# Leaving out waits that the same engine has already been through, on all engines

**Profiler page.** One profiled execution on the slowest core, in us unless ns is written; L12 is line 12 of the kernel. 1 busy time (PEld: TensorE's weight loads), 2 busy tenths in 40 slices (PEclk: granted clock), 3 DMA queues, 4 the chain that ended last, 5 costly groups with the idle time before them and its releaser, 6 DMA issues.

```text
span 1934.6 us, 44898 instructions; the slowest of 8 cores (1915.7 to 1934.6 us)
## 1 busy us (share of the span) xinstructions
PE 1807.0 (93%) x12882; PEld 1065.4 (55%) x12882; DVE 1282.7 (66%) x3234; ACT 1060.8 (55%) x2350; POOL 171.5 (9%) x270
## 2 busy tenths in 40 slices
PE   4999998998999999999999998999999899999998
PEld 3556554443445555655665665666655565665554
DVE  4442357877975777775687776687765777765444
ACT  5531146542245776755766766666755676564332
POOL 1001000000000100011110100100001000011110
PEclk9999998999998999999999999999999999999999
DMA  9955484355478543645643635634548465277554
GB/s 226 209 134 96 69 211 103 85 108 105 104 160 236 143 96 84 137 96 147 141 86 75 116 77 127 149 72 102 97 94 174 75 127 107 69 141 141 88 99 120
DMA packets 90642, 233.35 MB, mean 121 GB/s; under 512 B 8660, under 2 KB 30472, under 8 KB 89192
## 3 DMA queue, kind: packets, MB, share of 16 engines
q0 software_dynamic: 48048, 137.56, 40.9%
q1 hardware_dynamic: 42360, 92.93, 15.0%
HBM read 313.41 MB, written 45.65 MB: 186 GB/s over the span
## 4 chain that ended last, share of the span: by engine, by line
PE 72%; DVE 12%; ACT 6%; issue 5%; DMA 4%; DVEq 1%; ACTq 0%; SPq 0%
PE ps L1012 19%; PE ps L991 17%; PE ps L998 16%; PE ps L960 8%; PE ps L1191 4%; PE ps L966 2%; DMA sb_xr<-xin 2%; DVE sb_sg L1614 1%; DVE sb_scal L1614 1%; DVE sb_scal L1880 1%; DMA sb_wout<-sC 1%; DVE ps L1614 1%; DVE sb_actb L1614 1%; DVE sb_xr L1669 1%; PE ps L1165 1%
## 5 line engine op out<-in xcount | busy, mean ns | idle before, releaser
L991 PE MATMUL ps<-sb_hT,sb_ring 128*128 128x320 bf16 (+5 forms) x2640 | 474.3, 323 | 19.1 <-DVE sb_sg L1614 9.8
L998 PE MATMUL ps<-sb_hT,sb_ring 128*128 128x320 bf16 (+5 forms) x2640 | 469.5, 321 | 7.5 <-DVE sb_sg L1614 5.9
L1012 PE MATMUL ps<-sb_ring,sb_actb 128*128 128x512 bf16 x1892 | 435.8, 382 | 14.4 <-DVE sb_actb L1614 8.8
L991 PEld LDWEIGHTS ps<-sb_hT,sb_ring 128*128 128x128 bf16 x2640 | 252.8, 99 | 172.4 <-issue 31.4
L998 PEld LDWEIGHTS ps<-sb_hT,sb_ring 128*128 128x128 bf16 x2640 | 253.5, 98 | 158.2 <-issue 13.5
L1347 ACT ACTIVATE sb_sg<-ps 128x320 f32<-128x320 f32 (+5 forms) x276 | 132.7, 481 | 314.2 <-PE ps L991 239.4
L1012 PEld LDWEIGHTS ps<-sb_ring,sb_actb 128*128 128x128 bf16 x1892 | 180.4, 98 | 222.8 <-issue 27.9
L1669 DVE SCALAR_TENSOR_TENSOR sb_xr<-ps,sb_xr 128x512 f32<-128x512 f32 x344 | 230.9, 687 | 92.5 <-PE ps L1012 89.2
L1614 DVE TENSOR_TENSOR sb_actb<-sb_sg,ps 128x320 bf16<-128x320 f32 (+4 forms) x330 | 176.8, 537 | 119.8 <-PE ps L998 83.9
L1614 DVE TENSOR_TENSOR sb_sg<-sb_sg,ps 128x320 f32<-128x320 f32 (+5 forms) x276 | 148.2, 538 | 127.9 <-ACT sb_sg L1351 122.5
L960 PE MATMUL ps<-sb_win,sb_mix 128*128 128x512 bf16 (+1 forms) x1024 | 224.2, 365 | 5.4 <-DVE sb_mix L1614 3.7
(11 more groups left out here) (283 smaller groups left out, 2031.6 us busy)
## 6 DMA issues: line engine op xcount, KB each, us to landing
sb_ring<-wgu POOLq DMA_DIRECT2D x110, 512.0 KB, 7.3
sb_ring<-wd POOLq DMA_DIRECT2D x55, 512.0 KB, 8.5
sb_ring<-wgux POOLq DMA_DIRECT2D x44, 512.0 KB, 6.8
y<-sb_xr SPq DMA_DIRECT2D x43, 512.0 KB, 6.6
sb_mix<-win SPq DMA_DIRECT2D x8, 1426.0 KB, 15.0
sb_xr<-xin SPq DMA_DIRECT2D x22, 512.0 KB, 15.9
sb_ring<-wdx POOLq DMA_DIRECT2D x22, 512.0 KB, 6.6
x<-sb_xm SPq DMA_DIRECT2D x14, 512.0 KB, 3.0
```

Source lines behind the costliest of these rows:

```text
L991: m = e.matmul(ps[:, 0:w], wgu(p, j)[:, 0, dc, :], hTv(p)[:, dc, t0:t0 + w], start=dc == 0, stop=dc == 7)
L998: m = e.matmul(ps[:, 0:w], wgu(p, j)[:, 1, dc, :], hTv(p)[:, dc, t0:t0 + w], start=dc == 0, stop=dc == 7)
L1012: m = e.matmul(ps[0:nt, :], actv[:, jl, i * 128:i * 128 + nt], wd(p, gi, jl)[:, half * 512:(half + 1) * 512], start=jl == 0, stop=jl == nj ...
```

**Starting point.**

| | before |
|---|---|
| median time | 1933.82 us |
| the profiled execution's own time | 1936.13 us |
| its span, slowest core | 1934.6 us (cores 1915.7 to 1934.6) |
| granted TensorE clock, that core | 0.985 of full speed |
| TensorE matmuls busy | 1807.0 us, 93% |
| VectorE busy | 1282.7 us, 66% |
| ScalarE busy | 1060.8 us, 55% |
| GpSimd busy | 171.5 us, 9% |
| instructions of the program in the span | 44898 |

**Computes.**

```python
x = x + 0.5 * swiglu(rms_norm(x, n1), gate1, up1, down1)      # d 1024, d_ff 2816
proj = rms_norm(x, nm) @ w_in                                  # 2824 columns
y_m, state = mlstm_mixer(q_m, k_m, v_m, o_m, i_m, f_m, ...)    # 4 heads x 128, chunks of 128, carried state
y_a = swa_banded(q_a, k_a, v_a, sinks)                         # 8 heads x 64, window 128
x = x + concat([y_m, y_a]) @ w_out
x = x + 0.5 * swiglu(rms_norm(x, n2), gate2, up2, down2)
```

**Modification.** Each engine's program gets a record of the highest value that it has waited for on each semaphore. Every wait goes through the record and is written only if it asks for more. This replaces `e.wait_ge` in all waits of SyncE, GpSimd, TensorE, ScalarE and VectorE; the lists of steps, the instructions that do work, the buffers and what raises the semaphores are the same.

```diff
+class Passed:
+    def __init__(self, e):
+        self.e, self.reached = e, {}
+
+    def wait_ge(self, sem, value):
+
+        if value > self.reached.get(sem.name, 0):
+            self.e.wait_ge(sem, value)
+            self.reached[sem.name] = value
...
     @block.tensor
     def _(e):
+        passed = Passed(e)
         held = {}
 
         def take(b, line, *step):
 
             if b in held:
-                e.wait_ge(*held[b][0].at(*held[b][1]))
+                passed.wait_ge(*held[b][0].at(*held[b][1]))
             held[b] = (line, step)
...
     @block.scalar
     def _(e):
+        passed = Passed(e)
         def own():
-            e.wait_ge(*act.now())
+            passed.wait_ge(*act.now())
...
     @block.vector
     def _(e):
+        passed = Passed(e)
         def own():
-            e.wait_ge(*dve.now())
+            passed.wait_ge(*dve.now())
...
             elif k == 'dn':
                 p, gi, i, half = it[1:]
                 xh = xrow(p, i)[:, half * 512:(half + 1) * 512]
                 if gi:
-                    e.wait_ge(*dve.at('acc', p, gi - 1, i, half))
-                e.wait_ge(*pe.at('dn', p, gi, i, half))
+                    passed.wait_ge(*dve.at('acc', p, gi - 1, i, half))
+                passed.wait_ge(*pe.at('dn', p, gi, i, half))
...
             elif k == 'upd':
                 c = it[1]
-                e.wait_ge(*pe.at('upd', c))
-                e.wait_ge(*act.at('ex', c))
+                passed.wait_ge(*pe.at('upd', c))
+                passed.wait_ge(*act.at('ex', c))
                 if c >= FULL:
-                    e.wait_ge(*act.at('CTb', c - 1))
+                    passed.wait_ge(*act.at('CTb', c - 1))
                 own()
```

More of the change, by code:

```diff
@@ L743, in stage @@
                 if fc == 0:
[L745 to L748, removed]
+                    passed.wait_ge(*pe.at('s_OT'))
+                    passed.wait_ge(*act.at('s_yTs'))
+                    passed.wait_ge(*dve.at('s_yTm'))
+                    passed.wait_ge(*d_kv.at(2))
                 if fc >= 3:
-                    e.wait_ge(*act.at('fold', k - 3))
+                    passed.wait_ge(*act.at('fold', k - 3))
                 e.dma_start(out=wst[fc % 3], in_=wout_d[fc * 128:(fc + 1) * 128, :]).then_inc(d_wst[fc % 3].sem, 16)
@@ L878, in _ @@
             elif k == 'xs2':
-                e.wait_ge(*d_xsst.at(1))
-                e.wait_ge(*dve.at('xo', 31, 0))
-                e.wait_ge(*dve.at('xo', 31, 1))
+                passed.wait_ge(*d_xsst.at(1))
+                passed.wait_ge(*dve.at('xo', 31, 0))
+                passed.wait_ge(*dve.at('xo', 31, 1))
                 e.dma_start(out=xs, in_=xs1_d).then_inc(d_xs.sem, 16)
         for s in range(NSLOT):
[L884 to L891, removed]
+            passed.wait_ge(*d_st[s].at(len(range(s, SLOTS, NSLOT))))
+        passed.wait_ge(*d_xsst.at(2))
+        passed.wait_ge(*d_pout.at(5))
+        passed.wait_ge(*d_sstat.at(2))
+        passed.wait_ge(*d_kvold.at(2))
+        passed.wait_ge(*d_kv.at(2))
+        passed.wait_ge(*d_cout[0].at(4))
+        passed.wait_ge(*d_cout[1].at(4))
     @block.gpsimd
     def _(e):
+        passed = Passed(e)
         for it in P.orders['POOL']:
@@ L900, in _ @@
                 if n >= RING:
-                    e.wait_ge(*pe.last(users(n - RING)))
+                    passed.wait_ge(*pe.last(users(n - RING)))
                 if n in AFTER:
-                    e.wait_ge(*d_x[AFTER[n]].at(1))
+                    passed.wait_ge(*d_x[AFTER[n]].at(1))
                 e.dma_start(out=ring[:, n % RING, :], in_=by_pass(p, wgu1_d, wgux_d, wgu2_d)[j]).then_inc(d_w[n % RING].sem, 16)
@@ L929, in _ @@
                 m = it[1]
-                e.wait_ge(*d_rows.at(1))
+                passed.wait_ge(*d_rows.at(1))
                 for q in range(m - NSLOT + 1, m + 1):
-                    e.wait_ge(*d_st[q % NSLOT].at(q // NSLOT + 1))
+                    passed.wait_ge(*d_st[q % NSLOT].at(q // NSLOT + 1))
                 if m < FULL + 2:
-                    e.wait_ge(*dve.at('hn', m - 2))
+                    passed.wait_ge(*dve.at('hn', m - 2))
                 elif m == FULL + 2:
-                    e.wait_ge(*pe.last(('u', 1, 21, t) for t in range(len(tiles(1)))))
+                    passed.wait_ge(*pe.last(('u', 1, 21, t) for t in range(len(tiles(1)))))
                 else:
-                    e.wait_ge(*d_mst[xbuf(m)].at(xuse(m)))
+                    passed.wait_ge(*d_mst[xbuf(m)].at(xuse(m)))
                 e.indirect_dma_start(out=xmb(m), out_offset=None, in_=y_d[0:(m + 1) * 128, :],
@@ L1002, in _ @@
                 nt, nj = rows(p, i), len(GROUPS[gi])
-                e.wait_ge(*dve.last([('mul', p, j, t_) for j in GROUPS[gi] for t_ in range(len(tiles(p))) if i in chunks_of(p, t_)]))
+                passed.wait_ge(*dve.last([('mul', p, j, t_) for j in GROUPS[gi] for t_ in range(len(tiles(p))) if i in chunks_of(p, t_)]))
                 take(b, dve, 'acc', p, gi, i, half)
@@ L1095, in _ @@
                 take(b, dve, 'SwT', c)
-                e.wait_ge(*act.at('kT', c))
-                e.wait_ge(*act.at('qT', c))
+                passed.wait_ge(*act.at('kT', c))
+                passed.wait_ge(*act.at('qT', c))
                 for hd in range(4):
@@ L1111, in _ @@
                 take(b, dve, 'hnum', c)
-                e.wait_ge(*dve.at('SwT', c))
-                e.wait_ge(*dve.at('vaug', c))
+                passed.wait_ge(*dve.at('SwT', c))
+                passed.wait_ge(*dve.at('vaug', c))
                 for hd in range(4):
@@ L1119, in _ @@
                 take(b, dve, 'sm', c)
[L1120 to L1124, removed]
+                passed.wait_ge(*dve.at('SwT', c))
+                passed.wait_ge(*dve.at('wendb', c))
+                passed.wait_ge(*dve.at('nTb', c - 1))
+                passed.wait_ge(*act.at('qT', c))
+                passed.wait_ge(*act.at('kM', c))
                 wendb = SC[c % 2][:, 44:46].bitcast(BF16)
@@ L1142, in _ @@
                 take(b, dve, 'CT', c)
-                e.wait_ge(*dve.at('vw', c))
-                e.wait_ge(*act.at('kM', c))
+                passed.wait_ge(*dve.at('vw', c))
+                passed.wait_ge(*act.at('kM', c))
                 for hd in range(4):
@@ L1151, in _ @@
                 take(b, act, 'P', c, hp)
-                e.wait_ge(*act.at('qaT', c))
-                e.wait_ge(*act.at('kaT', c))
+                passed.wait_ge(*act.at('qaT', c))
+                passed.wait_ge(*act.at('kaT', c))
                 for g_ in range(2):
@@ L1170, in _ @@
                 take(b, dve, 'yba', c, hp)
-                e.wait_ge(*act.at('PT', c, hp))
-                e.wait_ge(*dve.at('va', c))
+                passed.wait_ge(*act.at('PT', c, hp))
+                passed.wait_ge(*dve.at('va', c))
                 for g_ in range(2):
@@ L1264, in _ @@
                 take(b, dve, 's_STs', kv)
-                e.wait_ge(*act.at('s_qsT'))
-                e.wait_ge(*act.at('s_KT', 3))
+                passed.wait_ge(*act.at('s_qsT'))
+                passed.wait_ge(*act.at('s_KT', 3))
                 for r in range(NS):
@@ L1283, in _ @@
                 take(b, act, 's_yTs')
-                e.wait_ge(*act.at('s_PTb'))
-                e.wait_ge(*dve.at('s_PnT'))
-                e.wait_ge(*dve.at('s_Vd', 1))
+                passed.wait_ge(*act.at('s_PTb'))
+                passed.wait_ge(*dve.at('s_PnT'))
+                passed.wait_ge(*dve.at('s_Vd', 1))
                 for r in range(NS):
@@ L1294, in _ @@
                 take(b, dve, 's_xs', 1)
-                e.wait_ge(*act.at('s_yTs'))
-                e.wait_ge(*dve.at('s_yTm'))
-                e.wait_ge(*act.at('fold', 15))
+                passed.wait_ge(*act.at('s_yTs'))
+                passed.wait_ge(*dve.at('s_yTm'))
+                passed.wait_ge(*act.at('fold', 15))
                 for fc in range(8):
@@ L1305, in _ @@
     def _(e):
+        passed = Passed(e)
         def own():
-            e.wait_ge(*act.now())
-        e.wait_ge(*dve.at('consts'))
+            passed.wait_ge(*act.now())
+        passed.wait_ge(*dve.at('consts'))
         for it in P.orders['ACT']:
@@ L1369, in _ @@
                 ss, rt, rs = statS[:, 0:1], statS[:, 1:2], statS[:, 2:3]
-                e.wait_ge(*m_landed(c))
+                passed.wait_ge(*m_landed(c))
                 if c:
-                    e.wait_ge(*pe.at('tp', c - 1))
-                    e.wait_ge(*dve.at('hn', c - 1))
+                    passed.wait_ge(*pe.at('tp', c - 1))
+                    passed.wait_ge(*dve.at('hn', c - 1))
                 else:
-                    e.wait_ge(*dve.at('mixbeg'))
+                    passed.wait_ge(*dve.at('mixbeg'))
                 own()
@@ L1442, in _ @@
                 c = it[1]
-                e.wait_ge(*pe.at('D', c))
+                passed.wait_ge(*pe.at('D', c))
                 if c == FULL:
-                    e.wait_ge(*act.at('fold', 15))
```

(77 more changed lines are left out.)

375 lines of the change are left out of this document (188 added, 187 removed).

**After the run.** The kernel now needs 1.0% less time.

The kernel with the change takes 1915.1 us (median) beside 1934.4 us before. The ratio is 0.9896 with a 95% interval of 0.9860 to 0.9932: 1.0% faster, by 19.3 us. The prediction was 1927 us. In some executions, here one of the four after (1942.3 us), the cores of one die show a lower granted clock and the time is longer; ratios are of the others.

The account below looks back on a forecast made before the run. The prediction took TensorE to bound the kernel, busy for 1807.0 of 1934.6 us. Its one gain, 7 us of "issue" time, gave 1933.8 - 7 = 1927 us, with a range of 1914 to 1937 us.

Parts of the forecast that it names:

- where a met wait costs: On all engines: a met wait is hidden behind queued work; it costs only behind one that held the engine; gain 7 us.
- on TensorE it hardly does: On TensorE, met waits take hardly any time: two groups of eight matmuls follow each other after 1.30 us despite two waits.
- the term for the hand-overs: In the chain's "issue" time, about 97 us: leaving out met waits gains about 7% of it, 7 us.
- a fifth of "issue": Upper case for the chain's "issue" time of 97 us: some 19 us gained if a fifth of it goes.
- within 0.5%: Whole kernel: the outcome that its time changes by no more than 0.5% either way, given a chance of 0.60.
- the clock: On TensorE, filled more densely: clock from 0.985 to 0.975 stretches matmuls 18 us, ending at 1945 us; slower by over 0.5%: 0.08.

**Why the prediction was right or wrong.**

**The main cause.** The 19.3 us come from waits that are already met, but stand behind one that held the engine, or behind work too short to cover them. Each then puts off the next instruction by 55 ns on ScalarE, 69 ns on VectorE and 106 ns on TensorE. Shown by runs: with VectorE's waits left out alone the kernel was faster by 0.73% (0.55 to 0.91), with TensorE's alone by 0.41% (0.27 to 0.54), with ScalarE's alone by 0.17% (0.06 to 0.28), with those of GpSimd and SyncE alone by 0.05%, which can't be told from none, and with all by 1.04%. With all 4895 met waits kept, but written ahead of those that hold, it was still faster by 0.59% (0.39 to 0.80), so at least this part, 57% of the gain, comes from their place and not from their number. Whether the rest is place too is not shown.

**Right: where a met wait costs.** The prediction said that a met wait is hidden while the engine has a queue of work, and what is left is one behind a wait that really held the engine. The records bear it out: on one core only 723 of 4562 met waits on the three computing engines ran in idle time, or 603 if only those count that start when the engine is already idle.

**Wrong: "on TensorE it hardly does".** This was concluded from two groups of eight matmuls of 162 ns each, behind which any wait is hidden. The mixer has groups of four transposes at 55 ns and of matmuls at 25 ns, and there two waits at 106 ns are not: one group started 0.19 us behind the last matmul ahead of it, and 0.03 us without the two waits. The late starts of 20 to 250 ns between groups of matmuls, and those of over 250 ns, beyond the fastest pace of each shape, sum up as follows (mean of cores 1, 5 and 7):

| waits left out on | late starts of 20 to 250 ns | those of over 250 ns |
|---|---|---|
| none (before) | 23.8 us | 122.4 us |
| TensorE | 18.0 us | 125.0 us |
| VectorE | 22.7 us | 115.6 us |
| ScalarE | 22.5 us | 126.9 us |
| none, met ones first | 21.0 us | 118.8 us |
| all engines | 18.5 us | 110.9 us |

TensorE's own waits make the small ones, VectorE's the long ones. Single cores of one kernel differ by up to 15 us in the last column, so only its rough order counts. TensorE alone brought 8 us where the prediction had almost nothing.

**Wrong in size: the term for the hand-overs, 7 us.** It was taken as 7% of the 97 us of "issue" on the chain (5% of the span; unrounded it is 104.0 us on that core), time in which an engine waits for nothing that the profile shows. On the chains of the eight cores "issue" fell from 111.2 to 102.1 us in the mean, which is 9.1 of the 18.9 us that their spans got shorter; about half of the gain lay outside it. Nor does it go with the gain: with ScalarE's waits left out alone it was 101.2 us, for 3 us gained, and with VectorE's alone 110.6 us, for 14 us. So "issue" is the wrong container for this cost. The sum that would have served is met waits in idle time times the distance between waits: 310 on VectorE, 284 on ScalarE and 129 on TensorE, 47 us together if no more than the idle time at each place is counted, as an upper bound; 19 us of it arrived. The measured 1915.1 us lies 12 us under the predicted 1927 us, just inside the range of 1914 to 1937 us, whose lower end allowed for a fifth of "issue" and not for this way of losing time, so that the range held is in part luck; the chance of 0.60 for "within 0.5%" was put on the wrong case.

**Right: the clock.** The way to the slower side was a lower granted clock for a fuller TensorE. It did not come: core 1 had 0.987 before and after, and the mean of the eight cores went from 0.987 to 0.988. By the prediction's own rate, 18 us for 0.010, that rise would be worth 1 to 2 us, an estimate; it is not the cause of 19 us.

**Open.** Why 310 met waits in idle time on VectorE are worth 14 us and 284 on ScalarE 3 us is in part a matter of where they stand. Of the met waits that start in idle time, those directly ahead of an instruction of the core's own chain are 49 to 60 on VectorE, 9 to 25 on ScalarE and 51 to 65 on TensorE, over the eight cores before the change; at the distances above that is 3.4 to 4.1 us, 0.5 to 1.3 us and 5.4 to 6.7 us. So nearly all of ScalarE's stand where nothing on the chain waits for them, as those ahead of the copy of the transposed input mostly do. This gives VectorE several times ScalarE's worth, and TensorE about its 8 us, but not VectorE's 14 us, which stays open. The single gains add up to 1.36%, the whole is 1.04%; the intervals allow for both a sum and an overlap.

**What to carry to other kernels.**

Write a wait only where it asks for more than the engine has already waited for. Where several remain, put first those that are met for certain, so that nothing stands between the one that holds and the instruction. To price such waits, count the ones in idle time or behind instructions shorter than the waits themselves, and multiply by the distance between two waits in the records, not by their recorded length. The product is an upper bound (here 47 us, for 19 us gained). Long matmul groups hide them; transposes, one-column matmuls and chains over VectorE don't.

**What was not expected of the hardware.**

Every 128th instruction of VectorE and ScalarE comes late where nothing hides it. Take the working instructions that stand directly behind a wait, with the engine idle. On core 1 before the change ScalarE has 1493 of them, and they start 62 ns after the wait's record starts (median); the 16 at position 59 of their 128, counted from the first record of the engine, all start 338 ns or more after it, and no other one starts over 300 ns after it. VectorE has 2005, with a median of 66 ns; all 11 at position 59 start 416 ns or more after the wait, and of the others a single one over 300 ns. With the distances between waits (55 and 69 ns) as the rule, such a start is late by about 280 ns on ScalarE and 350 ns on VectorE. The other seven cores have the same 16 and 11. On TensorE no such place stood out. Waits count as instructions here, so leaving out 1410 moves all these places. In sum they hardly changed: 14 on ScalarE and 12 on VectorE after, so 4.5 and 3.9 us before, 3.9 and 4.2 us after. So they are no visible part of the gain.

The cause of these late starts was not tested. The Trainium skill, "Runtime: NRT & Kernel Launch", section "Instruction fetch mechanics", has instructions fetched in blocks of 256 and calls the cost of crossing into the next mostly hidden. Here the late starts come at distances that are odd and even multiples of 128 (on ScalarE before: 5, 6, 1, 1 and 1 times 128 for the first), and those counted above are not hidden. Whether they have to do with the fetching of instructions no run here shows.
